# Up weights of experts 4 to 31 issued from ScalarE's queue, gate and down weights from SP's

## The chip, the cores and the metric

The kernel runs on one core of one Trainium2 chip. The metric is the device time of one execution in microseconds, the median of several runs. TensorE (PE) does the matmuls, ScalarE (ACT) and VectorE (DVE) what lies between them, GpSimd (POOL) little here, and SyncE (SP) issues nearly all DMAs. Sixteen DMA engines bring the weights from HBM to the on-chip buffer.

## The reference, cut to what matters

The model has 256 tokens of width 1024 and runs a chain of stages: a pooling mixer, a mixture of experts, latent attention, a second mixture of experts, and then six more feed-forward and mixer stages with their own weights. The change touches the two mixtures. Each has 32 experts with float32 weights: a gate and an up matrix of 1024 x 512 and a down matrix of 512 x 1024, 2 MB each.

```python
def hier_moe(h, rg_w, rg_b, re_w, re_b, w_gate, w_up, w_down):
    gp = jax.nn.softmax((ht @ rg_w + rg_b).astype(jnp.float32), axis=-1)   # 4 groups, the best one
    ...
    top_p, top_i = lax.top_k(jax.nn.softmax(el, axis=-1), TOP_K)           # two of its 8 experts
    gates = g_prob[:, None] * top_p / jnp.sum(top_p, axis=-1, keepdims=True)
    ...
    def expert_block(args):
        xr, e = args
        return (jax.nn.silu(xr @ w_gate[e]) * (xr @ w_up[e])) @ w_down[e]
    ...
    out = jnp.zeros((T, D), jnp.float32).at[row_tok].add(y * row_w[:, None])
```

The kernel runs all 32 experts of each mixture, each on up to 32 tokens that are gathered for it. All 64 experts' weights, 402 MB, pass through the on-chip buffer once.

## The kernel before, in words

Each engine has its own program, and semaphores order them. What follows is the mixture of layer l.

**The ring of weights.** Weights come in slabs: one gate, up or down matrix of an expert is one DMA of 128 partitions x 16 KB. A table made ahead (`RINGS`) gives each slab a slot, the semaphore that counts its landing, and the slab that had the slot before. There are 9 slots in the first mixture (`FIRST_NS`) and 10 in the second (`NS`). The slabs go round the slots in the order gate e, up e, down e-1 (`slabs_in`, L119). So in the first mixture a slab has the slot of the same kind three experts earlier: up e+3 follows up e. In the second, with ten slots, up e+3 mostly follows gate e.

**Issue.** SP's program (`sync_program`, L476) goes through all slabs of all stages in that order. `load_slab` (L449) waits until the slot's earlier slab has been used (`freed`, L298: `s_gate`, `s_up`, `s_dn` count the experts whose matrix TensorE is done with), and then issues the DMA (L455). The last slab of a mixture is issued as two halves, and then come the first units of the next stage, through the same queue.

**TensorE.** `step(e)` does, in this order: the gather of the tokens of four experts where e is a multiple of 4 (L700); the gate and up products of expert e (`gate_up`, L725); where e is a multiple of 4 the transposed gate rows of the group (L708, L709); the transpose of the hidden rows of expert e-1 (`turn_hidden`, L742); its down product (`down`, L759, for the last two experts L767); and once in four steps the sum into the tokens (`combine`, L787). Each product waits for the landing of its slab.

**ScalarE and VectorE.** ScalarE's `step(e)` waits for the up product of expert e, makes the Silu of its gate (L1605), copies the gate rows where e is a multiple of 4 (L1610, which `turn_hidden` waits for), and evicts half of the down result once in four steps (L1616). VectorE multiplies the Silu with the up product (L2241) and copies the transposed hidden rows (L2248). ScalarE issues a few small DMAs of its own in later stages (`next_rows`, L1565 and L1569).

From expert 27 on the steps stand in both branches of a test for experts with too many tokens; in these runs the second branch is taken.

Of the kernel before, what the change touches and what calls it, by code (L numbers as in the profile page):

```python
# [61 lines left out]
EARLY = 2  # L62
STAGES = ["pool", "moe0", "mla", "moe1", "ffn00", "mix0", "ffn01", "ffn10", "mix1", "ffn11"]
# [106 lines left out]
def build(nc, W):  # L170
    with ExitStack() as ctx:  # L171
# [114 lines left out]
        def slot_view(s):  # L286
            if s == FIRST_NS:
                return SEAT[:, :]
            return RING[:, s, :] if s < HOME else WK[:, WORK - (FIRST_NS - s) * SLOT:WORK - (FIRST_NS - s - 1) * SLOT]
# [8 lines left out]
        def freed(name):  # L298

            if name == "pm":  # L300
                return s_pg, 9
            if name == "pool_w":
                return s_po, 8
            if name[0] == "gate":
                return s_gate, 32 * name[1] + name[2] + 1
            if name[0] == "up":
                return s_up, 32 * name[1] + name[2] + 1
            if name[0] == "down":
                return s_dn, 33 * name[1] + name[2] + name[3] + 1
            return s_unit, name[1] + 1  # L310
# [135 lines left out]
            return v.rearrange("p (b n) -> p b n", b=2)  # L446


        def load_slab(sp, name):  # L449
            s, _, before = RINGS[name]  # L450
            if before is not None:
                sp.wait_ge(*freed(before))
            width = slabs[name].shape[1]
            dst = RING[:, s, 2048:2048 + width] if name[0] == "unit" else slot_view(s)[:, 0:width]
            sp.dma_start(dst, slabs[name]).then_inc(s_slot[s], 16)  # L455
# [20 lines left out]
        def sync_program(sp):  # L476
            xsrc = W["x"].rearrange("(b p) n -> p b n", p=128)
            for b in range(2):
                sp.dma_start(X[:, b, :], xsrc[:, b, :]).then_inc(s_x_in[b], 16)
            sp.dma_start(VE[:, 0:NVEC0], W["vec"][:, 0:NVEC0]).then_inc(s_ve, 16)  # L480
            sp.dma_start(CS[:, 0:NCST0], W["cst"][:, 0:NCST0]).then_inc(s_cs, 16)

            a, b = ROWS["pool_b"][0], ROWS["r0"][0]
            sp.dma_start(HT[0:1, :, :].rearrange("p c n -> p (c n)"), W["rows"][0:1, a:a + 2048]).then_inc(s_first, 16)
            sp.dma_start(RB[0:1, 2, 0:80], W["rows"][0:1, b:b + 80]).then_inc(s_first, 16)
            for k, stage in enumerate(STAGES):
                for i, name in enumerate(slabs_in(stage)):
                    s = RINGS[name][0]
                    if s == EARLY_SLOT and i < NS and stage == "moe1":

                        sp.wait_ge(s_unit, 10)
                        sp.wait_ge(s_qr, 4)
                    elif s >= HOME and i < NS and stage == "moe1":
                        sp.wait_ge(s_unit, UNIT["ffn00"])
                        if s == FIRST_NS:

                            sp.wait_ge(s_lg, 4)
                    if i >= EARLY or STAGES[k - 1][:3] != "moe":
                        load_slab(sp, name)
                    if stage == "mla" and i == 4:  # L500

                        sp.wait_ge(s_ve, 16)
                        sp.wait_ge(s_cs, 16)
                        sp.wait_ge(s_first, 32)
                        sp.dma_start(CS[:, NCST0:NCST], W["cst"][:, NCST0:NCST]).then_inc(s_cs, 16)
                        sp.dma_start(VE[:, NVEC0:NVEC], W["vec"][:, NVEC0:NVEC]).then_inc(s_ve, 16)
                        sp.dma_start(RB[:, 2, :], row_of("final")).then_inc(s_first, 16)
                if stage[:3] == "moe":
                    l = int(stage[3])

                    for name in slabs_in(STAGES[k + 1])[0:EARLY]:
                        load_slab(sp, name)
                    sp.wait_ge(s_flag, l + 1)
                    over = sp.value_load(FLAG[0:1, l:l + 1], min_val=0, max_val=1)
                    with sp.If(over > 0):
                        overflow_loads(sp, l)
            for b in range(2):
                for h in range(2):
                    sp.wait_ge(*((s_x, 2 * len(STAGES) - 1 + b) if h else (s_xh, 2 * len(SECOND) - 1 + b)))
                    sp.dma_start(W["out"][128 * b:128 * b + 128, 512 * h:512 * h + 512],  # L520
                                 X[:, b, 512 * h:512 * h + 512]).then_inc(s_out, 16)
            sp.wait_ge(s_unit, UNITS)
            sp.wait_ge(s_psq, 24)
            sp.wait_ge(s_out, 64)
# [917 lines left out]
        def scalar_program(ac):  # L1442
# [128 lines left out]
            def moe(l):  # L1571
# [27 lines left out]
                def step(e):  # L1599
                    if e < 32:  # L1600
                        g, pb = e // 4, e % 2
                        ac.wait_ge(s_up, 32 * l + e + 1)
                        if e >= 2:
                            ac.wait_ge(s_hg, 32 * l + e - 1)
                        ac.activation(mo.HG[:, pb, :], PS[:, pb, 0:128], ACT.Silu).then_inc(s_silu, 1)  # L1605
                        if e % 4 == 0:
                            ac.wait_ge(s_grt, 8 * l + g + 1)
                            if g >= 2:
                                ac.wait_ge(s_cb, 32 * l + 4 * (g - 2) + 4)
                            ac.activation(mo.GT[:, g % 2, :], PS[:, 3, 0:256], ACT.Copy).then_inc(s_gt, 1)  # L1610
                    if e and e < 32 and (e - 1) % 4 == 3:
                        g = (e - 1) // 4
                        ac.wait_ge(s_dn, 33 * l + e)
                        if g:
                            ac.wait_ge(s_cb, 32 * l + 4 * g)
                        ac.activation(mo.Y[:, 0:512], PS[:, 4, :], ACT.Copy).then_inc(s_ya, 1)  # L1616
                    if e == 30:
                        ac.wait_ge(s_dn, 33 * l + 30)
                        ac.wait_ge(s_cb, 32 * l + 28)
                        ac.activation(mo.Y[0:64, 0:512], PS[0:64, 4, :], ACT.Copy).then_inc(s_ya, 1)  # L1620
                    if e > 30:
                        ac.wait_ge(s_dn, 33 * l + (31 if e == 31 else 33))
                        for q in (0, 2):
                            ac.activation(mo.Y[32 * e - 928:32 * e - 896, 256 * q:256 * q + 256],
                                          PS[32 * q:32 * q + 32, 2 if e == 31 else 0, 0:256],
                                          ACT.Copy).then_inc(s_yqa, 1)
# [1099 lines left out]
        @block.sync  # L2726
        def _(sp):
            sync_program(sp)
# [168 lines left out]
```

## Time and profile before

| | us |
|---|---|
| median of 3 runs | 2056.9 (2054.51 to 2061.02) |
| the profiled execution | 2053.74 |
| its span, first to last instruction | 2051.9 |
| first mixture, gate product of expert 0 to the last sum | 55.65 to 496.48 |
| second mixture, the same | 612.77 to 1048.31 |

Mean granted TensorE clock over the span: 0.989 of full speed. A clock of 1.00 is the higher of TensorE's two levels, 2.4 GHz, and 0.50 the lower, 1.2 GHz. Over the span TensorE is busy 95%, ScalarE 33%, VectorE 43%; the DMA queue of SP (q1 in the rows) takes 71.8% of the sixteen engines' time and that of ScalarE (q10) 0.5%.

How to read it: the shares are means over stages with different limits. The slices of the page show that the DMA engines are at 9 tenths or more in the two mixtures and at 3 to 7 tenths in most slices after them. In a row of a timeline, the bracket is the time that the engine was idle before the row and what ended it; "DMA" there is the landing of a slab, "issue" that nothing in the profile shows what it waited for.

### The profile page before, as it was taken

The numbers are of one execution on the slowest core, as the hardware profiler recorded it, in microseconds if no ns is written. First come the engines' busy times: TensorE is split into PE (matmuls) and PEld (weight loads), VectorE is DVE, ScalarE is ACT, GpSimd is POOL, SyncE is SP. The second block draws the span as 40 slices with busy tenths as digits, with TensorE's granted clock in tenths as the row PEclk, the third lists the DMA queues.
The fourth block names the chain that finished last, engine by engine and source line by source line (L and its number), as shares of the span: only waits on it lengthen the run. The fifth ranks groups of instructions, "written<-read, shape, count | busy, mean of one in ns | idle before, by whom it ended". The sixth has DMA issues, their size and how long they took to land. (4 is left out here: it accounts for less than half of the span.)

```text
span 2051.9 us, 36391 instructions
## 1 busy us (share of the span) xinstructions
PE 1942.2 (95%) x16088; PEld 1382.5 (67%) x16088; DVE 878.8 (43%) x1395; ACT 671.5 (33%) x1138; POOL 60.5 (3%) x97
## 2 busy tenths in 40 slices
PE   7999989988999999999989999999999999999998
PEld 5644444445875444444458888878888888887887
DVE  4111111104651111111156656875655665786663
ACT  2000000004440000000054546674545554675552
POOL 0000000000000000000020000010000000011000
PEclk8999999999999999999999999999999999999999
DMA  9999999998769999999976545336555655425551
GB/s 411 385 428 429 430 428 429 430 427 365 267 246 424 429 429 430 429 429 428 429 288 217 189 171 186 127 125 220 186 183 191 210 187 185 164 96 187 187 192 68
DMA packets 56767, 598.33 MB, mean 292 GB/s; under 512 B 6291, under 2 KB 6803, under 8 KB 9747
## 3 DMA queue, kind: packets, MB, share of 16 engines
q1 hardware_dynamic: 55444, 592.44, 71.8%
q10 hardware_dynamic: 1152, 3.41, 0.5%
q8 instruction: 132, 2.16, 0.4%
q14 instruction: 39, 0.32, 0.0%
HBM read 594.78 MB, written 1.05 MB: 290 GB/s over the span
## 5 line engine op out<-in xcount | busy, mean ns | idle before, releaser
L1979 DVE TENSOR_TENSOR SPLIT<-RING,SPLIT 128x2048 fp32r<-128x2048 f32 (+2 forms) x178 | 398.8, 2255 | 141.2 <-ACT SPLIT L1457 140.9
L1126 PE MATMUL PS<-HTB,SPLIT 128*128 128x512 f32 x1152 | 406.3, 398 | 0.0
L759 PE MATMUL PS<-RING,WK 128*32 128x512 f32 x816 | 362.8, 598 | 35.7 <-DVE WK L2248 26.9
L1457 ACT ACTIVATE SPLIT<-RING 128x2048 fp32r<-128x2048 f32 (+2 forms) x178 | 332.6, 1888 | 46.0 <-DMA RING<-in_units 46.0
L1127 PE MATMUL PS<-HTB,SPLIT 128*128 128x256 f32 x1152 | 322.5, 280 | 0.0
L759 PEld LDWEIGHTS PS<-RING,WK 128*32 128x32 f32 x816 | 86.0, 110 | 275.1 <-issue 235.1
L1126 PEld LDWEIGHTS PS<-HTB,SPLIT 128*128 128x128 f32 x1152 | 216.4, 188 | 52.6
L1605 ACT ACTIVATE WK<-PS 128x128 f32<-128x128 f32 x64 | 17.7, 277 | 678.5 <-PE PS L725 678.5
L1127 PEld LDWEIGHTS PS<-HTB,SPLIT 128*128 128x128 f32 x1152 | 217.3, 189 | 0.2
L725 PE MATMUL PS<-RING,WK 128*32 128x128 f32 x5696 | 187.2, 277 | 5.5 <-issue 4.2
L725 PEld LDWEIGHTS PS<-RING,WK 128*32 128x32 f32 x5696 | 162.8, 110 | 29.1 <-issue 25.0
L2241 DVE TENSOR_TENSOR WK<-WK,PS 128x128 f32<-128x128 f32 x64 | 18.4, 287 | 331.2 <-ACT WK L1605 331.2
L595 PE MATMUL PS<-SPLIT,HFL 128*128 128x512 f32 x352 | 137.2, 390 | 0.0
L597 PE MATMUL PS<-SPLIT,HFH 128*128 128x512 f32 x352 | 137.0, 389 | 0.0
L596 PE MATMUL PS<-SPLIT,HFH 128*128 128x512 f32 x352 | 136.9, 389 | 0.0
L595 PE MATMUL PS<-SPLIT,HTB 128*128 128x512 f32 (+1 forms) x312 | 124.6, 399 | 6.0 <-DVE SPLIT L1979 5.1
L597 PE MATMUL PS<-SPLIT,HTB 128*128 128x512 f32 (+1 forms) x312 | 121.6, 390 | 0.0
L596 PE MATMUL PS<-SPLIT,HTB 128*128 128x512 f32 (+1 forms) x312 | 121.4, 389 | 0.0
L2229 DVE TENSOR_TENSOR X<-X,PS 128x512 f32<-128x512 f32 x64 | 43.9, 687 | 131.2 <-PE PS L787 131.2
L2219 DVE TENSOR_TENSOR WK<-PS,VE 128x512 f32<-128x512 f32 x30 | 20.7, 691 | 149.3 <-PE PS L700 149.3
L597 PEld LDWEIGHTS PS<-SPLIT,HFH 128*128 128x128 f32 x352 | 66.1, 188 | 13.7
L595 PEld LDWEIGHTS PS<-SPLIT,HFL 128*128 128x128 f32 x352 | 66.1, 188 | 13.7
(341 smaller groups left out, 2339.6 us busy)
## 6 DMA issues: line engine op xcount, KB each, us to landing
RING<-in_units SPq DMA_DIRECT2D x171, 1024.0 KB, 4.8
RING<-in_w_down SPq DMA_DIRECT2D x53, 2048.0 KB, 31.9
RING<-in_w_gate SPq DMA_DIRECT2D x45, 2048.0 KB, 29.5
RING<-in_w_up SPq DMA_DIRECT2D x44, 2048.0 KB, 32.4
WK<-in_w_up SPq DMA_DIRECT2D x17, 2048.0 KB, 33.5
WK<-in_w_gate SPq DMA_DIRECT2D x16, 2048.0 KB, 31.8
WK<-in_w_down SPq DMA_DIRECT2D x6, 2048.0 KB, 35.2
SEAT<-in_w_up SPq DMA_DIRECT2D x3, 2048.0 KB, 26.7
```

The source lines that it names most:

```text
L595: pe.matmul(out, ll, rh, start=start, stop=False)
L596: pe.matmul(out, lh, rl, start=False, stop=False)
L597: return pe.matmul(out, lh, rh, start=False, stop=stop)
L725: t = pe.matmul(PS[32 * q:32 * q + 32, pb, z * 128:z * 128 + 128], mo.XE[:, g % 2, c, 32 * i:32 * i + 32], v[:, c, 128 * q:128 * q + 128], ...
L759: t = pe.matmul(PS[32 * i:32 * i + 32, 4 + h, :], mo.HE[:, pb, 32 * f:32 * f + 32], v[:, c, 512 * h:512 * h + 512], start=f == 0, stop=f == 3)
L1126: pe.matmul(out.rearrange("p (z b n) -> p z b n", z=2, b=2), wh, HTB[:, :, :, c, :], start=start, stop=False)
L1127: return pe.matmul(pair(out[:, 0:256]), wl, HTH[:, :, c, :], start=False, stop=stop)
L1457: ac.activation(unit_part(u, 0), loaded(u), ACT.Copy).then_inc(s_hi, 1)
L1979: dv.tensor_tensor(unit_part(u, 1), loaded(u), unit_part(u, 0).bitcast(F32), ALU.subtract).then_inc(s_lo, 1)
L2219: dv.tensor_tensor(mo.XE[:, g % 2, 4 * r:4 * r + 4, :], PS[:, 2 + r, :].rearrange("p (c n) -> p c n", c=4), gain[:, 4 * r:4 * r + 4].unsqu ...
L2229: dv.tensor_tensor(x, x, PS[:, sum_bank(g, b) + h, :], ALU.add).then_inc(added(l, g, b, h)[0], 1)
L2241: dv.tensor_tensor(mo.HG[:, 2 + pb, :], mo.HG[:, pb, :], PS[:, pb, 128:256], ALU.mult).then_inc(s_hg, 1)
```

## The change

`load_slab` is now called by two engines. SP leaves out the ups of experts 4 to 31 of both mixtures. ScalarE issues the up of expert e+3 right behind the Silu of expert e, for e from 1 to 28. Slots, landing semaphores and waits before each DMA are the same. The gates, the downs, the first four ups of each mixture and all units stay with SP, in the order that they had.

```diff
+        def by_scalar(name):
+
+            return name[0] == "up" and name[2] >= 4
+
         def load_slab(sp, name):
             s, _, before = RINGS[name]
             if before is not None:
@@ -495,7 +499,7 @@
-                    if i >= EARLY or STAGES[k - 1][:3] != "moe":
+                    if (i >= EARLY or STAGES[k - 1][:3] != "moe") and not by_scalar(name):
                         load_slab(sp, name)
@@ -1603,6 +1607,8 @@
                         ac.activation(mo.HG[:, pb, :], PS[:, pb, 0:128], ACT.Silu).then_inc(s_silu, 1)
+                        if e + 3 < 32 and by_scalar(("up", l, e + 3)):
+                            load_slab(ac, ("up", l, e + 3))
                         if e % 4 == 0:
                             ac.wait_ge(s_grt, 8 * l + g + 1)
```

SP's queue in the first mixture, from the gate of expert 4 on, before:

```order
L455 DMA RING<-in_w_gate 128x4096 [waits s_gate]
L455 DMA RING<-in_w_up 128x4096 [waits s_up]
L455 DMA RING<-in_w_down 128x4096 [waits s_dn]
L455 DMA WK<-in_w_gate 128x4096 [waits s_gate]
L455 DMA WK<-in_w_up 128x4096 [waits s_up]
```

The same place after the change:

```order
L459 DMA RING<-in_w_gate 128x4096 [waits s_gate]
L459 DMA RING<-in_w_down 128x4096 [waits s_dn]
L459 DMA WK<-in_w_gate 128x4096 [waits s_gate]
L459 DMA RING<-in_w_down 128x4096 [waits s_dn]
L459 DMA RING<-in_w_gate 128x4096 [waits s_gate]
```

The ups are gone from SP's queue, and a gate is followed by the down of the expert before it (RING and WK are the two places where slots lie).

ScalarE's queue in the first mixture, from the Silu of expert 0 on, before (L1605 is the Silu, L1610 the copy of the gate rows, L1616 an eviction):

```order
L1605 ACTIVATE WK<-PS 128x128 [waits s_up]
L1610 ACTIVATE WK<-PS 128x256 [waits s_grt]
L1605 ACTIVATE WK<-PS 128x128 [waits s_up]
L1605 ACTIVATE WK<-PS 128x128 [waits s_hg,s_up] x3
L1610 ACTIVATE WK<-PS 128x256 [waits s_grt]
L1616 ACTIVATE WK<-PS 128x512 [waits s_dn]
```

The same place after the change (the Silu is now L1609, the copy L1616, the eviction L1622):

```order
L1609 ACTIVATE WK<-PS 128x128 [waits s_up]
L1616 ACTIVATE WK<-PS 128x256 [waits s_grt]
L1609 ACTIVATE WK<-PS 128x128 [waits s_up]
L459 DMA RING<-in_w_up 128x4096 [waits s_up]
L1609 ACTIVATE WK<-PS 128x128 [waits s_hg,s_up]
L459 DMA WK<-in_w_up 128x4096 [waits s_up]
L1609 ACTIVATE WK<-PS 128x128 [waits s_hg,s_up]
L459 DMA RING<-in_w_up 128x4096 [waits s_up]
L1609 ACTIVATE WK<-PS 128x128 [waits s_hg,s_up]
L459 DMA RING<-in_w_up 128x4096 [waits s_up]
L1616 ACTIVATE WK<-PS 128x256 [waits s_grt]
L1622 ACTIVATE WK<-PS 128x512 [waits s_dn]
```

From the Silu of expert 1 on, a DMA stands behind each Silu, and at every fourth expert it stands ahead of the copy of the gate rows.

## Rows read from the trace of the kernel before

**Rows 1.** Windows: us, busy per engine (count), TensorE clock, DMA share, GB/s.
```profile
60.00:300.00 240.00, 226.62 (x2781) 115.77 (x2774) 33.66 (x90) 9.05 (x27) 0.00 (x0) 1.00 1.01 429
300.00:490.00 190.00, 167.83 (x2045) 86.44 (x2036) 24.70 (x59) 7.88 (x22) 0.00 (x0) 0.97 1.01 428
...
307.20:310.60 3.40, 2.95 (x4) 0.71 (x5) 0.00 (x0) 0.00 (x0) 0.00 (x0) 0.50 0.98 419
```

**Rows 2.** Timeline of PE, two gathers: start, us, instructions; bracket: idle before, releaser.
```profile
203.24 3.84 PE L700 MATMUL PS<-WK,XS 128*128 128x128 f32 x32
...
257.75 3.84 PE L700 MATMUL PS<-WK,XS 128*128 128x128 f32 x32
```

**Rows 3.** DMA issues: KB, median us to landing, at 60:120, 300:360, 960:1020.
```profile
RING<-in_w_up SPq DMA_DIRECT2D x3, 2048.0 KB, 23.0
...
RING<-in_w_up SPq DMA_DIRECT2D x3, 2048.0 KB, 37.9
...
RING<-in_w_up SPq DMA_DIRECT2D x2, 2048.0 KB, 43.5
```

**Rows 4.** Timeline of PE: downs of experts 18, 26, 28, 30 and 31, first mixture.
```profile
307.65 8.49 PE L759 MATMUL PS<-RING,WK 128*32 128x512 f32 x16 [2.72 <-DMA RING<-in_w_down]
...
428.09 7.05 PE L759 MATMUL PS<-RING,WK 128*32 128x512 f32 x16 [0.63 <-DVE WK L2248]
...
456.31 7.03 PE L759 MATMUL PS<-RING,WK 128*32 128x512 f32 x16 [1.24 <-DMA RING<-in_w_down]
...
486.09 1.93 PE L767 MATMUL PS<-RING,WK 128*32 128x256 f32 x32 [2.26 <-DMA RING<-in_w_down]
488.56 1.07 PE L767 MATMUL PS<-WK 128*32 128x256 f32 x16 [0.54 <-DMA WK<-in_w_down]
490.94 1.07 PE L767 MATMUL PS<-WK 128*32 128x256 f32 x16 [1.31 <-DMA WK<-in_w_down]
```

**Rows 5.** Timeline of PE: up 27, downs 26 and 28, up 31, downs 30, 31, second mixture.
```profile
974.08 0.42 PE L725 MATMUL PS<-RING,WK 128*32 128x128 f32 x7 [1.15 <-DMA RING<-in_w_up]
...
979.94 7.05 PE L759 MATMUL PS<-RING,WK 128*32 128x512 f32 x16 [0.48 <-DVE WK L2248]
...
1008.55 7.03 PE L759 MATMUL PS<-WK 128*32 128x512 f32 x16 [1.63 <-DMA WK<-in_w_down]
...
1033.18 1.95 PE L725 MATMUL PS<-WK 128*32 128x128 f32 x64 [0.43 <-DMA WK<-in_w_up]
...
1038.02 4.27 PE L767 MATMUL PS<-RING,WK 128*32 128x256 f32 x48 [1.57 <-DMA RING<-in_w_down]
1042.77 1.07 PE L767 MATMUL PS<-RING,WK 128*32 128x256 f32 x16 [0.48 <-DMA RING<-in_w_down]
```

**Rows 6.** Timeline of ACT: Silu and gate-row copy; a DMA issue beside an activation.
```profile
210.78 0.28 ACT L1605 ACTIVATE WK<-PS 128x128 f32<-128x128 f32 x1 [15.10 <-PE PS L725]
211.11 0.38 ACT L1610 ACTIVATE WK<-PS 128x256 f32<-128x256 f32 x1
...
1118.24 0.42 ACT L1785 ACTIVATE HFH<-WK 128x256 fp32r<-128x256 f32 x1 [0.49 <-DVE WK L2469]
1118.25 0.34 ACTq L1565 DMA_DIRECT2D RB<-in_rows  x1
```

**Rows 7.** DMA from 1615 to 1621 us: all; per queue packets, MB, share; issues.
```profile
DMA packets 381, 1.42 MB, mean 236 GB/s; under 512 B 32, under 2 KB 160, under 8 KB 288
...
q10 hardware_dynamic: 288, 0.66, 54.3%
q1 hardware_dynamic: 93, 0.76, 39.5%
...
RING<-in_units SPq DMA_DIRECT2D x1, 1024.0 KB, 7.9
```

**Rows 8.** DMA issues of the whole span, from the page: KB, median us to landing.
```profile
RING<-in_units SPq DMA_DIRECT2D x171, 1024.0 KB, 4.8
```

**Rows 9.** Waits from 1040 to 1130 us: total, times, longest.
```profile
ACT SPLIT L1457 <- DMA RING<-in_units: 1.6, 2, 1.0
```

## The prediction

> **What bounds the kernel now.** I read the chain of the page first, but it only covers the last feed-forward stages, so I went to the stages that the change touches, the two mixtures of experts. The windows table comes first [rows 1]: from 60 to 300 us and from 300 to 490 us the DMA share is 1.01, at 428 to 429 GB/s, and TensorE is busy 227 of 240 us, then 168 of 190. The DMA engines are saturated in the whole stage, with TensorE close behind, and the two have to be weighed against each other per expert.
>
> One expert is three slabs of 2,097,152 bytes (gate, up, down). At 429 GB/s [rows 1] a slab takes 4.89 us and an expert 14.67 us. TensorE's own need is read from the timeline of its instructions [rows 2]: the gather of one group of four experts starts at 203.24 and the next at 257.75, with no wait for a DMA between, so 54.51 / 4 = 13.63 us. TensorE is 1.04 us an expert faster than the transfers. It starts a stage behind them, on a ring of nine slots that were filled early, and gains on them until it stands at an empty ring. The time from issue to landing shows that lead going away [rows 3]: 23.0 us for an up slab at 60 to 120 us, 37.9 at 300 to 360, 43.5 at the end of the second mixture. From then on TensorE waits for DMAs: first at 307.65 us, later before several downs up to the last one [rows 4]; in the second mixture from 974 us [rows 5]. The last part of each stage is bound by the transfers, with the slabs landing in just the order in which TensorE wants them.
>
> A check on this reading: from the down of expert 26 to the down of expert 30, twelve slabs land, 12 x 4.89 = 58.7 us. Down 30 is used as it lands, at 486.09 and 1038.02 [rows 4, 5]; so down 26 should land at 427.4 and 979.3. TensorE uses it at 428.09 and 979.94.
>
> **The change part by part.** *What is moved.* Of the 32 ups of each mixture, 28 leave SP's queue for ScalarE's: 56 DMAs of 2 MB. SP loses 56 issues, which cost nothing today, since SP waits for free slots and the ring is full behind it. ScalarE issues the up of expert e+3 after the Silu of expert e, whose up projection has just freed the slot, or something older has (the second mixture, ten slots). The added wait is met when it comes.
>
> *ScalarE's time.* An issue takes 0.34 us there, and it stands beside an activation of the same engine (1118.24 and 1118.25 us [rows 6]); it holds back what is next in the queue. Behind the Silu of every fourth expert that is the copy of the gate rows, which TensorE waits for. Today it starts 0.33 us after the Silu's start (210.78, 211.11 [rows 6]), so the issue just fits. Bounds: 0, or 0.34 us at 14 places, 4.8 us. I take 0: most of these places lie where TensorE waits for a slab anyway. Below nothing there is no room, as nothing is taken from ScalarE.
>
> *The order of landing.* This is the term that decides. Today one queue serves the slabs in order of issue. With two, the up has only its own queue ahead of it. The trace has one place where both queues carry traffic at once [rows 7]: from 1615 to 1621 us ScalarE's queue moved 0.66 MB and SP's 0.76 MB, and the 1 MB unit on SP's queue took 7.9 us to land in place of the median 4.8 [rows 8]. Both are served side by side, in about equal parts; I take one half. The bounds are a queue that is served in order of issue (nothing changes) and one that gets all it asks for.
>
> The Trainium skill, "DMA: Bandwidth & Descriptors", section "Queues, rings and completion order", says that each engine goes round-robin between the queue rows that have work, packet by packet. The trace agrees as far as the row of 1615 us goes; that half of a saturated stream is given up to the second queue, no row here shows.
>
> With one half, a lone up lands after 2 x 4.89 plus the fixed part. A 1 MB unit lands in 4.8 us of which 2.4 are bytes, so 2.4 are fixed [rows 8]; together 12.2 us, instead of 38 to 43. It is needed three experts after its issue, 3 x 13.63 = 41 us. So it lies in its slot for some 28 us, two experts, before it is used, and the two slabs' time that it took was taken from the gates and downs. The engines move no more bytes than before, so the last slab of the stage lands when it did. But on the way there the gates and downs are late.
>
> *What that costs at the stage's end.* When TensorE stands before down 26, ups up to 29 have landed; still to come until down 30 are the gates 28 to 31 and the downs 27 to 30, eight slabs, plus up 31 and most of up 30: 9.5 to 10 slabs, not twelve. Down 26 then lands 46.5 to 48.9 us before 486.09, at 437.2 to 439.6, and before 1038.02 at 989.1 to 991.5. That is 9.1 to 11.5 us after its use today in the first mixture, 9.2 to 11.6 in the second. After it TensorE needs its own 13.63 us an expert, gates and downs now come every 9.78, and the ups are there: it waits no more. The waits that follow down 26 today fall away: 0.6, 2.26, 0.54 and 1.31 in the first mixture, 4.7 us [rows 4]; 0.97, 0.43, 1.57 and 0.48 in the second, and 1.27 us because its down 30 ran slow (4.27 us for 48 matmuls, where 1.93 for 32 and 1.07 for 16 make 3.0), 4.7 us too [rows 4, 5]. (Of the waits at 456.31 and 1008.55 us I leave out 0.66, which stands there for the hidden rows in any case.) Against them, a down after a wait can run slower: 8.49 us after the wait of 2.72 at 307.65, not 7.05 as at 428.09 [rows 4]. From 307.2 to 310.6 us the granted clock was 0.50, the lower of its two levels, 1.2 GHz [rows 1]. That is 1.4 us, now in front of work that bounds. The sum is 9.1 to 11.5, less 4.7, plus 1.4: 5.8 to 8.2 us for the first mixture, 5.9 to 8.3 for the second. I take 7 each, 14 us.
>
> *What takes some of it back.* The units of the next stage land no later than now, while the stage begins later. At the start of the feed-forward stage ScalarE waits 1.6 us for units [rows 9]; I take 1 us of that back.
>
> *The sum.* The profiled execution took 2053.7 us. 2053.7 + 14 - 1 = 2066.7. The median of the runs shown is 3.2 us above the profiled one, so I forecast 2070 us.
>
> **The rivals.** *The order of landing stays* (same time, 2057 us). For it: the issue order hardly moves, all 16 engines are shared, and nothing but the small rows of 1615 us shows that a second queue is let in before a long first one. Against it: in those rows the unit took 7.9 us beside a transfer that was issued on the other queue.
>
> The Trainium skill, the same page, section "Issuing engines are not separate DMA queues", says that DMAs started from several engines run on the same 16 engines and interleave, so that only the sequencer's time for issuing is saved. SP's issuing is hidden here, so by it alone the sum would be 0 and the time 2057 us; the trace agrees that there is no idle DMA time to win.
>
> *Two queues carry more* (faster). The slabs land sooner and the landing-bound ends move in. Each per cent of rate is 4.3 us of a stage's 430. To beat the 7 us of my sum it takes 1.6%, 436 GB/s; at 3%, 442 GB/s, the stages gain 13 - 7 each, 2057 - 12 = 2045 us. For it: nothing but that no row shows two full queues. Against it: a DMA share of 1.01 at a steady 429 GB/s.
>
> *Two queues carry less* (slower than my forecast). From 1615 to 1621 us the engines were 94% busy and moved 236 GB/s in all, though in packets smaller than a slab's [rows 7]. A loss of 2 to 3% is 9 to 13 us a stage beside my 14 in all: 2088 to 2096 us. The same would come of a share below a third for the ups, since then TensorE waits for them.
>
> **How the numbers follow.** I give 0.68 to the forecast, with its own range of 2062 to 2080 (5 to 10 us a stage, 4.8 us for ScalarE, and the 3 us by which runs differ from the profile); 0.14 to the unchanged order; 0.08 to the faster case; 0.10 to the lower rate. The range that leaves out at most two in ten runs from 2056 to 2088. What a measurement of this kernel can tell from no change is 0.3%, 6.2 us: above 2063 is slower. That holds for nearly all of the forecast and for the lower rate, 0.77; within the bound lie the unchanged order and the forecast's lower edge, 0.15; faster, 0.08.
>
> **What would show it.** In the profile of the changed kernel, ups on ScalarE's queue land in 12 to 14 us, and gates and downs of the first mixture reach 30 to 38 us some ten experts earlier than now. Two slabs, 9.8 us at 1.04 an expert, are a lead of nine experts, 130 us: TensorE's first wait for a gate or down comes between 170 and 220 us, not at 307, and in the second mixture before 900. The last downs (30 and 31) are used without a wait, and each mixture ends 6 to 8 us later while the DMA engines stay at 429 GB/s. I am wrong if the ups land in 30 us or more (the order stayed), if the waits sit before the ups (the share was too small), or if the two mixtures differ in GB/s from now by over one per cent.

## The result, and the profile after

| | before | after |
|---|---|---|
| median, us (runs timed in turn on one chip) | 2055.7 (4 runs) | 2071.2 (4 runs, 2068.12 to 2074.24) |
| ratio, 95% interval | | 1.0076 [1.0056, 1.0095] |
| the profiled execution, us | 2053.74 | 2074.24 |
| first mixture, from and to, us | 55.65, 496.48 | 54.26, 504.89 |
| its length | 440.8 | 450.6 |
| between the mixtures | 116.3 | 118.7 |
| second mixture, from and to | 612.77, 1048.31 | 623.57, 1069.00 |
| its length | 435.5 | 445.4 |
| from there to the end of the span | 1003.6 | 1003.4 |

The change makes the kernel slower, by 15.5 us in the medians; the forecast was 2070. A second set of runs of both kernels gave 1.0058 [1.0045, 1.0071], +11.9 us (e9 below). The profiled execution after is the slowest of its four runs, so the profiles differ by more, 20.5 us: 9.8 in the first mixture, 9.9 in the second, 2.4 between, nothing behind, and 1.4 the other way, as the first mixture began that much earlier. Between the mixtures stands a stretch of 6.8 us at the lower clock, from 615 us on, which the kernel before doesn't have; the same stretch, beginning between 604 and 614 us, stands in the profiles of e2, e8 and e9, of which e2 and e8 cost much less in all.

In the code of the changed kernel the gate and up products stand at L729, the down at L763 (L771 for the last two experts), the transpose of the hidden rows at L746, the Silu at L1609 and the copy of the gate rows at L1616. First the page of after: the span, the two queues (packets, MB, share of the sixteen engines' time), and the issues of slabs (KB, median us from issue to landing).

```profile
span 2072.4 us, 36391 instructions
...
q1 hardware_dynamic: 47380, 475.00, 58.0%
q10 hardware_dynamic: 9216, 120.85, 13.8%
...
RING<-in_w_down SPq DMA_DIRECT2D x53, 2048.0 KB, 34.8
RING<-in_w_gate SPq DMA_DIRECT2D x45, 2048.0 KB, 36.4
RING<-in_w_up ACTq DMA_DIRECT2D x39, 2048.0 KB, 14.6
```

The ups that ScalarE issues land in 14.6 us, where an up took 23.0, 37.9 and 43.5 us before [rows 3], and the gates and downs on SP's queue take 36.4 and 34.8. Both queues together move what SP's moved alone. So the order of landing is no longer the order of issue: every up of expert 4 and later jumps the queue.

Second, the windows of after (us, busy time of PE, PEld, DVE, ACT and POOL with counts, TensorE clock, DMA share, GB/s): the two stretches of [rows 1], the two whole mixtures, and the end of each.

```profile
60.00:300.00 240.00, 220.48 (x2665) 112.08 (x2661) 31.91 (x80) 8.65 (x25) 0.00 (x0) 0.99 1.01 429
300.00:490.00 190.00, 169.63 (x1931) 84.38 (x1920) 22.88 (x55) 6.56 (x19) 0.00 (x0) 0.95 1.00 425
...
54.26:504.89 450.63, 409.19 (x4977) 209.43 (x4976) 61.54 (x154) 22.73 (x62) 0.14 (x1) 0.97 0.99 421
...
623.57:1069.00 445.43, 406.69 (x4978) 208.97 (x4978) 61.76 (x154) 22.26 (x58) 0.00 (x0) 0.98 0.99 420
...
640.00:990.00 350.00, 321.41 (x3843) 163.02 (x3835) 47.06 (x116) 12.84 (x37) 0.00 (x0) 0.99 1.01 429
990.00:1060.00 70.00, 61.96 (x756) 32.09 (x754) 7.55 (x16) 2.97 (x8) 0.00 (x0) 0.93 0.96 405
480.00:504.80 24.80, 22.59 (x348) 12.52 (x347) 6.67 (x15) 5.90 (x13) 0.04 (x1) 1.00 0.90 343
```

The same windows of the kernel before, for the whole mixtures, the same long stretch of the second, and the end of the first.

```profile
55.65:496.48 440.83, 403.54 (x4977) 208.04 (x4976) 61.54 (x154) 22.38 (x60) 0.00 (x0) 0.99 1.00 425
...
612.77:1048.31 435.54, 403.25 (x4978) 208.49 (x4978) 61.73 (x154) 22.21 (x58) 0.00 (x0) 0.99 1.00 427
...
630.00:980.00 350.00, 325.75 (x3948) 166.95 (x3938) 47.52 (x118) 13.10 (x38) 0.00 (x0) 0.99 1.01 429
...
472.00:496.40 24.40, 18.69 (x218) 8.80 (x216) 5.22 (x11) 5.32 (x10) 0.00 (x0) 1.00 1.00 421
```

Three things are to be read here. While the stage is saturated the rate is the same, 429 GB/s in 60 to 300 us and in 350 us of the second mixture: two queues carry neither more nor less than one. In those stretches TensorE does less: 2,665 matmuls where it did 2,781 by 300 us [rows 1]. And the end of each mixture has turned round: TensorE, which waited for the last slabs, is busy 22.6 of the last 24.8 us, and the DMA engines fall to 343 GB/s, from 421: the last slabs are in before TensorE wants them, and the next stage's units wait for slots that it still uses. TensorE's work was pushed from the stretch in which the transfers set the pace to the end, where TensorE sets it.

Over the whole first mixture the 9.8 us split into 5.65 us more of busy time (403.54 to 409.19, the same 4,977 matmuls) and 4.15 us more of idle time (37.29 to 41.44). In the second it is 3.4 and 6.5. Where the idle time is, the timeline of PE shows (start, us, instructions; in brackets the idle time before and what ended it).

```profile
168.32 7.03 PE L763 MATMUL PS<-RING,WK 128*32 128x512 f32 x16 [0.84 <-DMA RING<-in_w_down]
...
197.87 7.03 PE L763 MATMUL PS<-RING,WK 128*32 128x512 f32 x16 [3.34 <-DMA RING<-in_w_down]
...
227.19 8.53 PE L763 MATMUL PS<-RING,WK 128*32 128x512 f32 x16 [2.25 <-DMA RING<-in_w_down]
...
256.82 8.72 PE L763 MATMUL PS<-RING,WK 128*32 128x512 f32 x16 [1.93 <-DMA RING<-in_w_down]
...
316.16 8.41 PE L763 MATMUL PS<-RING,WK 128*32 128x512 f32 x16 [3.10 <-DMA RING<-in_w_down]
...
405.13 10.00 PE L763 MATMUL PS<-RING,WK 128*32 128x512 f32 x16 [2.76 <-DMA RING<-in_w_down]
...
436.88 4.05 PE L729 MATMUL PS<-RING,WK 128*32 128x128 f32 x66 [4.57 <-issue]
...
441.81 7.05 PE L763 MATMUL PS<-RING,WK 128*32 128x512 f32 x16 [0.48 <-DVE WK L2254]
...
496.76 1.93 PE L771 MATMUL PS<-RING,WK 128*32 128x256 f32 x32
498.51 1.91 PE L771 MATMUL PS<-WK 128*32 128x256 f32 x32
...
822.10 9.73 PE L763 MATMUL PS<-RING,WK 128*32 128x512 f32 x16 [3.75 <-DMA RING<-in_w_down]
```

The first wait for a down comes at 168 us, where it came at 307.65 [rows 4]; there are seven, 15.5 us in all (six are shown), each in front of a down. The row at 441.81 is the down of expert 26, 428.09 before [rows 4]. The last two downs, at 496.76 and 498.51, stand without a bracket: their waits of 2.26, 0.54 and 1.31 us [rows 4] are gone. In the second mixture the first such wait is at 822.10. Before, the first wait for a slab there was one of 1.28 us, in front of the down at 948.73; [rows 5] begin behind it, at 974.08, which the prediction took for the first.

```profile
948.73 7.03 PE L759 MATMUL PS<-RING,WK 128*32 128x512 f32 x16 [1.28 <-DMA RING<-in_w_down]
```

### The profile page after: what moved, and what is told of

Read it like the earlier page. It is cut to its first block and busy times, and to the rows that moved or that the text cites. A ratio compares the mean times of both kernels' runs of the same rounds, so it can differ in the third digit from the quotient of the medians.

```text
span 2072.4 us, 36391 instructions
## 1 busy us (share of the span) xinstructions
PE 1953.0 (94%) x16088; PEld 1386.5 (67%) x16088; DVE 878.9 (42%) x1395; ACT 671.7 (32%) x1138; POOL 60.5 (3%) x97
## 3 DMA queue, kind: packets, MB, share of 16 engines
q10 hardware_dynamic: 9216, 120.85, 13.8%
## 5 line engine op out<-in xcount | busy, mean ns | idle before, releaser
L763 PE MATMUL PS<-RING,WK 128*32 128x512 f32 x816 | 375.6, 615 | 49.0 <-DMA RING<-in_w_down 25.5
L763 PEld LDWEIGHTS PS<-RING,WK 128*32 128x32 f32 x816 | 88.1, 113 | 299.0 <-issue 265.0
L1609 ACT ACTIVATE WK<-PS 128x128 f32<-128x128 f32 x64 | 17.8, 278 | 707.5 <-PE PS L729 707.5
L729 PE MATMUL PS<-RING,WK 128*32 128x128 f32 x5696 | 186.0, 277 | 9.5 <-issue 9.5
L729 PEld LDWEIGHTS PS<-RING,WK 128*32 128x32 f32 x5696 | 163.0, 111 | 33.1 <-issue 31.1
## 6 DMA issues: line engine op xcount, KB each, us to landing
RING<-in_w_down SPq DMA_DIRECT2D x53, 2048.0 KB, 34.8
RING<-in_w_gate SPq DMA_DIRECT2D x45, 2048.0 KB, 36.4
RING<-in_w_up ACTq DMA_DIRECT2D x39, 2048.0 KB, 14.6
WK<-in_w_gate SPq DMA_DIRECT2D x16, 2048.0 KB, 36.4
WK<-in_w_up ACTq DMA_DIRECT2D x15, 2048.0 KB, 14.6
```

Source lines behind the costliest of these rows:

```text
L729: t = pe.matmul(PS[32 * q:32 * q + 32, pb, z * 128:z * 128 + 128], mo.XE[:, g % 2, c, 32 * i:32 * i + 32], v[:, c, 128 * q:128 * q + 128], ...
L763: t = pe.matmul(PS[32 * i:32 * i + 32, 4 + h, :], mo.HE[:, pb, 32 * f:32 * f + 32], v[:, c, 512 * h:512 * h + 512], start=f == 0, stop=f == 3)
```

## The experiments

The theory: the loss comes from the order in which slabs land. An up that jumps the queue takes the time of a gate or down that is wanted before it. Rivals: a cost of having two queues at all (contention, another rate); ScalarE's time for the issues; and a stall of TensorE behind the branch at expert 27, which grew from 2.73 us at 423.55 to the 4.57 us in the row at 436.88. "us over before" is from the medians of runs on one chip; between the groups e1 to e4, e5 to e8 and e9 to e12 the chip differs.

| | what differs from after | ratio, 95% interval | us over before |
|---|---|---|---|
| e9 | nothing | 1.0058 [1.0045, 1.0071] | 11.9 |
| e1 | first mixture alone | 1.0021 [1.0011, 1.0031] | 3.9 |
| e8 | second mixture alone | 1.0033 [1.0022, 1.0045] | 6.3 |
| e2 | up of e+2, not e+3 | 1.0019 [1.0009, 1.0029] | 3.8 |
| e11 | up of e+1 | one run | 104 |
| e5 | downs in place of ups | 1.0050 [1.0037, 1.0063] | 9.8 |
| e6 | every second slab in order of need | 1.0012 [1.0003, 1.0022] | 1.7 |
| e3 | all slabs from ScalarE | 1.0029 [1.0018, 1.0039] | 5.8 |
| e7 | the same, two orders mended | 1.0000 [0.9992, 1.0009] | 0 |
| e4 | branch at 20 in place of 27 | 1.0065 [1.0053, 1.0077] | 13 |
| e12 | the same again | 1.0071 [1.0058, 1.0084] | 13.4 |
| e10 | up issued behind the gate-row copy | 1.0057 [1.0044, 1.0070] | 11.6 |

**e1, one mixture.**

```diff
-            return name[0] == "up" and name[2] >= 4
+            return name[0] == "up" and name[1] == 0 and name[2] >= 4
```

> Only the first mixture's ups go to ScalarE's queue. Order theory (a slab in the lighter queue lands some two slabs ahead of its turn, and gates and downs are late by as much): half of the change's 15.5 us, so 7 to 9 us over the kernel before, with the second mixture as before (436 us). Rival, a cost that is paid once (for instance at the seam between two stages): near 0 or near 15 us.

Measured 2059.67 (12 runs) against 2055.8: 1.0021, some 4 us, less than was expected. In its profile the second mixture takes 435.5 us, to the tenth what it took before, and the first 448.3. The loss stays in the stage whose ups are moved. The first mixture of this profile began 5 us earlier than before's, at 50.3, and ended at 498.6; e8, whose first mixture is unchanged, began at 50.1 and ended at 492.6. By that pair the change moved the end by 6.0 us. Why some executions begin 5 us earlier was not looked into further than that the stretch at the lower clock around 34 us is shorter in them.

**e8, the other mixture.**

```diff
-            return name[0] == "up" and name[2] >= 4
+            return name[0] == "up" and name[1] == 1 and name[2] >= 4
```

> Only the second mixture's ups go to ScalarE's queue, the other half of the change. Order theory with both mixtures alike: 7 to 9 us; with what the first mixture alone has cost (4 us) taken from the whole (15 us): 9 to 12 us. Rival, a cost that needs both halves (the delay of the first mixture makes that of the second larger): 4 to 6 us.

Measured 2062.41 (9 runs), 1.0033, +6.3 us; its second mixture takes 446.4 us, 10.9 more than before in this profile. The 6.3 us are less than the 7 to 12 that were expected and just above the 4 to 6 of the rival, a cost that needs both halves; the interval, 4.5 to 9.3 us, decides between them no further.

**e9** is the changed kernel again, beside new runs of the kernel before, with nothing altered but a blank line.

> The changed kernel itself, unchanged, for a tighter interval: the two halves measured 4.3 and 6.3 us over the kernel before, 10.6 together, the whole 15.4 us in few runs. If the halves add, 9 to 13 us; if the first mixture's delay makes the second's loss larger, 14 to 17 us.

Measured 2067.4 (5 runs) against 2055.51 (11 runs): +11.9 us. 3.9 + 6.3 = 10.2: within the intervals the two halves make up the whole, and for a cost that needs both no more than the 1.7 us between is left in the medians. Its profile holds the mixtures at 447.6 and 442.3 us, +6.8 and +6.8.

**e2 and e11, the distance.** The up of the expert after next, and of the next, in place of three ahead.

```diff
-                        if e + 3 < 32 and by_scalar(("up", l, e + 3)):
-                            load_slab(ac, ("up", l, e + 3))
+                        if e + 2 < 32 and by_scalar(("up", l, e + 2)):
+                            load_slab(ac, ("up", l, e + 2))
```

> ScalarE issues the up of expert e+2, not e+3, behind the Silu of expert e: each up is issued one expert (13.6 us) later, still 27 us ahead of its use, and 56 + 2 ups go by ScalarE's queue as in the change. Order theory: an up lands in 14 to 15 us, so its lead over its turn shrinks from two slabs to one, and 10.5 to 11 slabs are outstanding behind down 26 in place of 9.5 to 10; 3 to 9 us over the kernel before. Rival (the second queue costs as such: by contention, issue on ScalarE or a lower rate): as many DMAs on the same queues, so the same 15 us as the change, or more since the ups come later.

Measured 2059.55 (12 runs), 1.0019 [1.0009, 1.0029]. This has the same queue, the same number of issues and the same two-queue traffic as the change, and its ups land just as fast, as its page shows:

```profile
RING<-in_w_up ACTq DMA_DIRECT2D x39, 2048.0 KB, 14.7
```

Only the place at which the up steps into the line differs, nearer to its turn, and two thirds of e9's loss are gone. That is what the theory wants, and contention or a cost on ScalarE, with as many DMAs and issues as in the change, would not give it. With e+1 the up is late instead:

```diff
-                        if e + 3 < 32 and by_scalar(("up", l, e + 3)):
-                            load_slab(ac, ("up", l, e + 3))
+                        if e + 1 < 32 and by_scalar(("up", l, e + 1)):
+                            load_slab(ac, ("up", l, e + 1))
```

> ScalarE issues the up of expert e+1 behind the Silu of expert e, two experts later than the change. Order theory: the up needs 14 to 15 us to land and is wanted 10 to 14 us after its issue, so it no longer lands ahead of its turn but behind: TensorE waits for an up at most experts, 1 to 5 us each, 28 experts in two mixtures; the experts take some 15.5 to 17 us, 50 to 130 us over the kernel before. Rival (a later issue only removes the lead): as the kernel before.

Measured 2159.24, in one run. The largest of its waits for a slab (total us, times, longest) from 54 to 600 us:

```profile
PE PS L729 <- DMA RING<-in_w_up: 18.4, 11, 4.7
```

One expert's time, 13.63 us, does not cover a landing of 13.3 us (its page) with a Silu and an issue ahead of it, and TensorE waits before the ups.

**e5, other slabs.** The downs 3 to 30 go to ScalarE, and the ups back to SP.

```diff
-            return name[0] == "up" and name[2] >= 4
+            return name[0] == "down" and 3 <= name[2] <= 30
...
+                    for name in ([("down", l, e + 2, 0)] if 1 <= e <= 28 else []):
+                        if by_scalar(name):
+                            load_slab(ac, name)
```

> The mirror of the change: the downs of experts 3 to 30 go by ScalarE's queue, gates and ups stay with SP; again 28 slabs a mixture, one in three. Order theory: what is in the lighter queue lands ahead of its turn whatever it is, so downs land in about 15 us and TensorE waits for gates and ups; 10 to 20 us over the kernel before. Rival (it is the ups' own path: the issue right behind the Silu, the copy of the gate rows behind it): the downs are issued at the end of ScalarE's step, ahead of no copy, so near the kernel before, 0 to 5 us.

Measured 2065.94 (5 runs), 1.0050, +9.8 us, just under the 10 to 20 that were expected. Two rows of its page, and the largest wait of TensorE for a DMA between 610 and 1060 us:

```profile
RING<-in_w_down ACTq DMA_DIRECT2D x47, 2048.0 KB, 14.9
...
RING<-in_w_up SPq DMA_DIRECT2D x44, 2048.0 KB, 39.5
```

```profile
PE PS L729 <- DMA RING<-in_w_up: 13.3, 3, 5.9
```

Now the downs land in 14.9 us, the ups in 39.5, and the waits have moved from the downs to the ups. What is late is something that was left in the long queue, whichever matrix it is.

**e6, two queues in order of need.** Every second slab goes to ScalarE, each behind the use of its own slot, 42 of each mixture.

```diff
-            return name[0] == "up" and name[2] >= 4
...
+            odd = {"gate": name[2] % 2 == 1, "up": name[2] % 2 == 0, "down": name[2] % 2 == 0}[name[0]]
+            return odd and (3 <= name[2] <= 30 if name[0] == "down" else name[2] >= 4)
...
```

> Every second slab in the order of need goes by ScalarE's queue (the ups of even experts, the gates of odd ones, the downs of even ones), the others by SP's: 42 slabs a mixture on ScalarE's queue, both queues with the same bytes. Order theory: with equal bytes in both, one half each keeps the order of landing to within one slab, so most of the loss is gone: 0 to 6 us over the kernel before. Rival (two queues at once cost as such, in rate, in contention or for the fetching of instructions): more traffic on the second queue than in the change, so 15 us or more.

Measured 2057.82 (12 runs), 1.0012 [1.0003, 1.0022]. From its page:

```profile
q10 hardware_dynamic: 13248, 179.57, 20.7%
...
RING<-in_w_down SPq DMA_DIRECT2D x28, 2048.0 KB, 35.2
RING<-in_w_down ACTq DMA_DIRECT2D x25, 2048.0 KB, 27.7
```

ScalarE's queue moved half as much again as in the changed kernel (179.57 MB against 120.85), and the loss is a seventh of e9's. With both queues about equally long, no slab jumps far: 27.7 against 35.2 us for the downs. A cost of two queues as such would have grown.

**e3 and e7, one queue, but ScalarE's.** All slabs of the ring after the first few go out from ScalarE in their old order, with the first seven units of the stage that follows.

```diff
...
+            return name[0] in ("gate", "up", "down") and name[2] >= (3 if name[0] == "down" else 4)
...
-                        if e + 3 < 32 and by_scalar(("up", l, e + 3)):
-                            load_slab(ac, ("up", l, e + 3))
+                        for name in after_silu(l, e):
+                            if by_scalar(name):
+                                load_slab(ac, name)
```

> Gates, ups and downs from expert 4 on (downs from 3 on) and the first seven units of the next stage all go by ScalarE's queue, in the order of the kernel before; SP's queue is empty meanwhile. Order theory: one queue, order kept, so the time of the kernel before, -2 to +3 us. Rival (issue on ScalarE delays its copies or Silus, or ScalarE's queue is the slower one): three times the issues of the change on ScalarE, so at least as slow as the change, +15 us or more.

Measured 2061.62 (8 runs), 1.0029 [1.0018, 1.0039]: a miss, as this should have cost nothing. Its trace shows two reasons that are not the theory's. Among its waits from 54 to 505 us:

```profile
PE PS L769 <- ACT WK L1640: 8.2, 7, 1.3
...
PE PS L794 <- DMA WK<-in_w_down: 4.2, 2, 2.4
```

Two issues between the Silu and the gate-row copy make the copy late (8.2 us where 4.7 stood before), and SP, with nothing before them in its queue, sends 1.66 MB of tables for the next stage at 440 to 500 us, ahead of the last slabs, so that the last downs wait 4.2 us. e7 takes both away, and what each cost alone is not shown: it issues behind the copy, and SP waits for the seventh unit before the tables. The rest is as in e3.

```diff
+                        sp.wait_ge(*landed(("unit", 6)))
...
-                        if e + 3 < 32 and by_scalar(("up", l, e + 3)):
-                            load_slab(ac, ("up", l, e + 3))
...
+                        for name in after_silu(l, e):
+                            if by_scalar(name):
+                                load_slab(ac, name)
```

> The kernel with all slabs on ScalarE's queue again, with its two side effects taken out: the issues stand behind the copy of the gate rows, not ahead of it (that copy came 0.6 us later at 14 places), and SP's 1.6 MB of tables wait until the first seven units have landed, so they don't overtake the last slabs. Order theory: the order is kept, so -2 to +3 us against the kernel before. Rival (ScalarE's queue or its issues are slower): still 6 us or more.

Measured 2056.15 (11 runs), 1.0000 [0.9992, 1.0009]. From its page:

```profile
q10 hardware_dynamic: 27936, 373.31, 42.8%
...
RING<-in_w_down ACTq DMA_DIRECT2D x47, 2048.0 KB, 32.5
```

373.31 MB through ScalarE's queue, three times the change's 120.85, at no cost, as long as the slabs land in the old order. This is the strongest evidence: ScalarE's queue, its engine and its issues are free; the order is not. In the mixtures it is one long queue again, so that two long ones side by side cost little is e6's to show.

**e4 and e12, the branch.** The steps of experts 20 to 26 also stand behind the test, on all engines, so that TensorE comes to it at another place.

```diff
-            early = 27
+            early = 20
...
-                for e in range(27):
+                for e in range(20):
```

> The change, with the branch for overfull experts moved from expert 27 to expert 20 in every engine. In the changed kernel TensorE stands 4.6 and 4.4 us at up 27 with no slab to wait for, right behind that branch, while it is the bound until the stage's end. If that stall is the fetching of instructions behind the branch and lies on the path, it moves to a place where TensorE waits for slabs in any case: 4 to 10 us faster than the change, so 6 to 12 us over the kernel before. If it isn't on the path, or isn't of the branch: the change's 15 us.

> The change with the branch at expert 20 once more, on the same chip as the change itself. It measured 2.4 us under the change in other runs. If the stall behind the branch is on the path of the changed kernel, 2 to 5 us faster than the change here too; if that was noise, as the change.

Measured 2068.78 (6 runs), 1.0065, and 2068.95 (5 runs), 1.0071: the change's own loss. The single stall of 4.57 us is gone, and smaller ones stand in its place; from 50 to 500 us of e4:

```profile
PE PS L729 <- issue: 5.9, 5, 1.9
```

Five of at most 1.9 us, 5.9 in all, against the change's 4.6 and 1.5 in the same stretch. The rival that blames the stall is not borne out, as moving it gives nothing back; what the stalls are was not settled.

**e10, ScalarE's issue.**

```diff
-                        if e + 3 < 32 and by_scalar(("up", l, e + 3)):
-                            load_slab(ac, ("up", l, e + 3))
...
+                        if e + 3 < 32 and by_scalar(("up", l, e + 3)):
+                            load_slab(ac, ("up", l, e + 3))
```

The second place is behind the copy of the gate rows.

> The change, with the up issued behind the copy of the gate rows at every fourth expert, not ahead of it. That copy came 0.1 us later in the changed kernel (TensorE's wait for it is 0.78, not 0.68 us) at 14 places: at most 1.4 us to be had. Order theory: the landing order stays wrong, so no more than 0 to 2 us faster than the change. Rival (ScalarE's issue on TensorE's path is the main cost): near the kernel before.

Measured 2067.08 (6 runs), 1.0057 [1.0044, 1.0070], as the change. The wait for the copy is back at 9.5 us in both mixtures, 0.68 each, from 5.3 + 5.4 in the change:

```profile
PE PS L746 <- ACT WK L1614: 9.5, 14, 0.7
```

1.2 us of waits fewer, and nothing in the time that can be told from none.

## Why the prediction was right

The mechanism is the one that was predicted, and the experiments single it out. Point by point:

*What bounds the stage.* Right. 429 GB/s stays while the stage is saturated, by one queue, by two side by side (e6) or by ScalarE's alone (e7). One reading was off: in the second mixture TensorE first waits for a slab at 948.73 us, not at 974.

*ScalarE's time, taken as 0, bounds 0 and 4.8.* Near 0. The issue does not quite fit beside the Silu: the copy of the gate rows begins 0.44 us after the Silu's start, 0.33 before [rows 6].

```profile
212.36 0.28 ACT L1609 ACTIVATE WK<-PS 128x128 f32<-128x128 f32 x1 [17.75 <-PE PS L729]
212.37 0.33 ACTq L459 DMA_DIRECT2D RING<-in_w_up  x1
212.80 0.38 ACT L1616 ACTIVATE WK<-PS 128x256 f32<-128x256 f32 x1 [0.16 <-PE PS L713]
```

That is 0.1 us at 14 places, 1.2 us of waits in all, and e10 shows no more of it in the time.

*The share of the second queue.* One half was right, and the fixed part was mis-sized: an up took 14.6 us to land, not 12.2. The up that was issued at 212.37 and landed 14.4 us later shows both. The rows are the queues (packets, MB, share of the sixteen engines): SP's alone from 212.4 to 215 us, both from 216 to 224, and ScalarE's from 224.8 to 227.8.

```profile
q1 hardware_dynamic: 72, 1.05, 94.2%
...
q10 hardware_dynamic: 113, 1.85, 53.9%
q1 hardware_dynamic: 113, 1.59, 46.4%
...
q10 hardware_dynamic: 17, 0.02, 1.6%
```

For some 3 us after the issue nothing of the up moves; then ScalarE's queue gets a little over half until its 2 MB are through; and the landing is counted some 2 us behind the last of its large packets. Fourteen ups, spread over both mixtures, look alike. So about 5 us are fixed, where 2.4 had been read off a unit on a free queue. It made no difference to the mechanism: 14.6 is still far below three experts' 41 us. The Trainium skill, "DMA: Bandwidth & Descriptors", section "Queues, rings and completion order", has the engines go round-robin over the queues that hold work; the trace agrees, with 1.85 MB beside 1.59 in those 8 us.

*The cost at the end of the stage, 7 us each.* The lateness was sized rightly; what is given back behind it differs from one execution to the next, and one term, the slow clock, was too small for the first profile. The place to read it is the last slab that TensorE waits for, as behind it only TensorE's own pace is left. In the first mixture that is the down of expert 24, two before the down 26 of the forecast, and TensorE waited for it before, too. Here it is before and in e9; after, it is the row at 405.13 above.

```profile
396.63 7.03 PE L759 MATMUL PS<-RING,WK 128*32 128x512 f32 x16 [2.33 <-DMA RING<-in_w_down]
...
406.86 7.03 PE L763 MATMUL PS<-RING,WK 128*32 128x512 f32 x16 [2.30 <-DMA RING<-in_w_down]
```

| first mixture, us | before | after | e9 |
|---|---|---|---|
| from and to | 55.65, 496.48 | 54.26, 504.89 | 55.80, 503.43 |
| from its start to down 24 | 341.0 | 350.9 | 351.1 |
| from down 24 to its end | 99.85 | 99.76 | 96.57 |

The down is 9.9 and 10.1 us late, where down 26 was forecast to be late by 9.1 to 11.5. Of that, 4.7 us of waits were to be given back, less 1.4 for a slow clock: 3.3. In e9 it is 3.3, and the mixture is 6.8 us longer, as forecast. In the first profile it is 0.1, and the mixture is 9.8 us longer: the waits are gone, but the down at 405.13 took 10.00 us, not 7.03, and the stall at 436.88 was 4.57 us, not 2.73, with a slow stretch behind it.

The second mixture is alike. In e9 the last slab waited for is down 24 again, at 967.90 where it was at 948.73 before; from the start of the mixture (622.19 in e9) that is 9.8 us late, and 3.0 are given back. In the first profile it is down 22, at 940.15 where it was at 920.47 before, 8.9 us late, and behind it a further 1.0 is lost, with 10.2 us at the lower clock from 998 us on.

```profile
920.47 7.05 PE L759 MATMUL PS<-RING,WK 128*32 128x512 f32 x16 [0.66 <-DVE WK L2248]
...
940.15 8.72 PE L763 MATMUL PS<-RING,WK 128*32 128x512 f32 x16 [2.89 <-DMA RING<-in_w_down]
...
967.90 7.03 PE L763 MATMUL PS<-RING,WK 128*32 128x512 f32 x16 [1.64 <-DMA RING<-in_w_down]
```

So down 26 itself, used at 441.81, did not wait for its slab (0.48 us for VectorE's copy). And the sum of all waits for slabs says little: in the first mixture it is 11.6 us before and 11.9 in e9, which took 6.8 us longer. The waits come earlier, and TensorE's own pace behind the last of them is what the stage then ends by.

The slow clock was to cost 1.4 us in each mixture; the busy time of TensorE grew by 5.65 and 3.4, and by 4.5 in the first of e9. The prediction counted one slow stretch, and there were several. Here is after at two of them, and around the wait of 3.34 us in front of the down at 197.87:

```profile
403.00:412.00 9.00, 6.87 (x10) 1.53 (x11) 0.00 (x0) 0.00 (x0) 0.00 (x0) 0.62 1.01 430
434.00:442.00 8.00, 4.64 (x68) 3.65 (x69) 0.49 (x2) 0.28 (x1) 0.00 (x0) 0.57 1.02 432
...
197.00:206.00 9.00, 8.13 (x26) 2.85 (x27) 0.00 (x0) 0.00 (x0) 0.00 (x0) 1.00 1.00 428
```

The clock means 0.62 and 0.57 are stretches of 6.8 us at 0.50, the lower level, 1.2 GHz, behind TensorE's waits of 2.76 and 4.57 us; the down at 405.13 took 10.00 us where 7.03 is usual. Before, a wait of 2.72 us had brought 3.4 us of it [rows 1, 4]. Four downs of the first mixture in the timeline above ran slow in this way, at 8.41 to 10.00 us; its downs from the ring took 220.7 us in all, 214.7 before. Read in windows of 1 us, the first mixture had 10.2 us at the lower clock before, in three stretches, and 27.3 after, in six; the second had 10.2 and 20.5. Not every wait brought one: behind the 3.34 us at 197.87 the clock stayed at 1.00. Which waits do is not settled here.

*What is taken back, 1 us.* Not seen: the stages behind the mixtures take 1003.4 us, 1003.6 before, and the stretch between grew by 2.4.

*From profile to median.* 3.2 us were added to the sum, as the median lay that much above the profile before; the profile after lies 3.0 above its median, so this step hit by luck. The sum itself was 13 us over before's profile; measured in medians it is 11.9 and 15.5, and that the forecast of 2070 lies 1.2 us from the first set's median is luck too: e9's is 2067.4.

*What was to show it.* Waits between 170 and 220 us (168.32), before 900 in the second mixture (822.10), gates and downs slow ten experts earlier (from 120 to 180 us they land in 37.7 and 34.0 us, 25.7 and 24.3 before), the last downs without a wait: all there. Two sizes were missed by a little: the ups landed in 14.6 us, not 12 to 14, and the mixtures of the first profile grew by 9.8 and 9.9 us, not 6 to 8 (6.8 and 6.8 in e9). One sign misled: the mean GB/s of the second mixture fell by 1.6%, more than the one per cent that was to count against the forecast. The windows above show why it is no lower rate of two queues: 429 as long as the stage is saturated, and only its end, now TensorE's, is below.

*The rivals.* The order did change. Two queues carry the same. The Trainium skill, the same page, section "Issuing engines are not separate DMA queues", says that issuing from several engines only saves the sequencer's time for it, since the same 16 engines carry all; by that alone the time would have stayed. The trace agrees on the shared engines, 429 GB/s either way, and e7 on the issuing, which is free. What the rule leaves out is that the interleaving changes who lands first, and in a stream in order of need this cost 11.9 to 15.5 us.

What stays open: what the stalls named "issue" are; why the first mixture sometimes begins 5 us earlier; which waits of TensorE bring a slow stretch; and how much each half costs alone. By its interval the first half costs 2.3 to 6.4 us, less than the 7 that were taken; the second's, 4.5 to 9.3, holds the 7.

## What to carry to other kernels

A long stream of weights that is issued in order of need on one saturated queue is already a schedule. Moving a part of it to a second queue won no bandwidth here and let that part jump ahead; if it was not the late one, the rest is late. Where a second engine must issue, give it its slabs in order of need, so that both queues are equally long (1.0012), or give it all of them (1.0000), and look at the landing times of both queues, not at the busy share.

## What the runs showed of the hardware

A 2 MB DMA on a short queue landed in 14.6 us beside a queue whose DMAs of the same size took 35 to 36 us, and in 14.9 (the downs of e5) beside 33.5 and 39.5; so it did whichever matrix it was. While it was served it got about half of the 429 GB/s (1.85 MB of 3.44 in 8 us), and some 5 of its 14.4 us passed without its bytes moving. And the price of a wait of TensorE can be more than the wait: behind 2.76 and 4.57 us of it the granted clock stood at 0.50 for 6.8 us, behind 3.34 us it did not fall, and through such stretches the busy time of a whole mixture grew by 3.4 to 5.65 us.
